# Moving the front of the next RWKV lane four places later inside the lane before it

## The chip, the cores and the metric

The kernel runs on one core of one Trainium2 chip. The metric is device time in microseconds (us), the median of several executions. Two executions are told apart when they differ by more than about 0.2%, some 4 us here.

## What is computed

One inference step of a two-layer backbone for 128 context tokens and 256 latent tokens, all in float32. Each layer is a mixer (one input projection whose columns feed a short convolution, a windowed attention with 8 query heads, and a bidirectional RWKV-7 time mixing with 4 heads; then an output projection) and a mixture of experts (top 2 of 32). The change touches the order of the mixer's work alone. Its RWKV part is a linear recurrence in each direction:

```python
def step(s, inp):
    r_t, w_t, k_t, v_t, a_t, b_t = inp
    sa = jnp.einsum('bhvk,bhk->bhv', s, a_t)
    s = (s * w_t[:, :, None, :] + sa[..., None] * b_t[:, :, None, :]
         + v_t[..., None] * k_t[:, :, None, :])
    return s, jnp.einsum('bhvk,bhk->bhv', s, r_t)
```

The decays w, the rates a and the normalised keys that enter it are computed beforehand from the projected tokens.

## The kernel before

Each layer is a mixer stage (`mixer_stage`) followed by rounds of experts, whose weights are streamed from HBM. The experts' first weights are requested when the mixer's last input of the output projection is ready (`mix_ready`), so what the mixer saves or loses is passed on to the end of the run.

**Engines.** Every engine runs its own program in order and waits on semaphores: TensorE (PE in the profile) multiplies, VectorE (DVE) and ScalarE (ACT) empty the PSUM banks and do the elementwise work, GpSimd (POOL) multiplies masks. ScalarE holds one table of functions at a time; sigmoid, exponential and square root lie in different tables, and a change of table is an instruction of its own (ACT_TABLE_LOAD).

**Lanes.** The RWKV part is worked off as four lanes, one for each direction and pair of heads: lanes 0 and 1 are forward, lanes 2 and 3 backward. A lane solves its recurrence in blocks: `scores` (products of the decayed operands, L591, evacuated by VectorE through a mask at L1333), seven `level` steps that double the solved block size, and a `solve` of nine steps (for each of three tiles "rhs", "sa" and "out"). One level is: first products on TensorE (L628, L624 for the last), copies by ScalarE (T1, L1094), second products (L648/L650, L643), additions by VectorE (L1374, L1367), and the next level needs those additions and a mask by GpSimd (L965). The solve runs L674/L675 (rhs), L682 (sa), L689 to L702 (out) on TensorE with a ScalarE copy (L1106) between them; VectorE makes the seed of the third rhs (L1411 to L1423).

**Slots.** Behind `scores`, behind each level and behind each solve step there is one place for other work, here called slot 0, slots 1 to 7 and slots 8 to 16. `lane(l, fill)` in `in_turn` puts one entry of `fill` into each slot. All engines walk the same list, so the order of every engine's program follows from it. What fills the slots of lanes 1 and 2:

- `att()`, the next unit of attention. Three kinds follow each other: values of one unit with the scores of the next (TensorE L798, L770, L774; VectorE reductions L1471 and three short operations L1473 to L1475; ScalarE exponentials L1126), scale (VectorE L1481 to L1484, waits for the exponentials), and turn (TensorE transposes L785, waits for the scaled values; ScalarE copies L1138). The list runs out behind slot 10 of lane 2.
- `front(l + 1, k)`, k = 0 to 8, the front of the next lane. Step 0: four shifts of keys and values by VectorE (L1248), the LoRA products on TensorE (L559 only for the first lane of a direction, so in lane 1 and not in lane 2; L568 for both), a tanh and a copy of L559's result (L1048, L1049), a sigmoid each for decay and rate (L1063, L1066). Step 1: two shifts, the scan of decays and two operations behind it (L1280 to L1282), a square (L1071), token-major values (L580, copy L1073). Step 2: two exponentials (L1076, L1077) and L1288. Step 3: a sum over each head (L574) and its square root (L1080). Steps 4 to 7, VectorE alone: L1291 and half a reciprocal; the other half and L1295; three products L1298 to L1300; the decayed operands L1312 to L1317. Step 8: L574 for the bonus, transposes L580 that wait for step 7, copies L1084, VectorE L1324 and L1325.
- `out(j)`, one column block of the output projection (TensorE L746, VectorE L1506); it needs all of attention.

The next lane's `scores` need step 7. Lane 0's slots hold input projections and the front of lane 1 and are not changed; lane 3 has no front to do, only `out`.

Of the kernel before, what the change touches and what calls it, by code (L numbers as in the profile page):

```python
# [74 lines left out]
def build(nc, a, o):  # L75

    ctx = ExitStack()
    with ctx:
# [273 lines left out]
        FRONT = 9  # L352
        SOLVE = ("rhs", "sa", "out")

        def in_turn(do):

            def lane(l, fill):  # L360

                fill = list(fill)

                def next_fill():
                    for step in (fill.pop(0) if fill else ()):
                        do(*step)

                do("scores", l)
                next_fill()
                for lev in range(LEVELS):  # L370
                    do("level", l, lev)
                    next_fill()
                for n in range(TILES):
                    for step in SOLVE:
                        do("solve", l, n, step)
                        next_fill()
                assert not fill

            def front(l, k):
                return [("front", l, k)] if k < FRONT else []  # L380


            units = [[("att_scores", 0)]]
            for u in range(len(UNITS)):
                units += [[("att_scale", u)], [("att_turn", u)], [("att_values", u)]]
                if u + 1 < len(UNITS):
                    units[-1].append(("att_scores", u + 1))
            units.reverse()

            def att():  # L390
                return units.pop() if units else []

            def out(j):
                return [("out_part", 0, j)]

            for k, steps in enumerate(((0,), (1,), (2,), (3, 4), (5, 6), (7,))):
                do("project", IN_ORDER[5 + k // 2], k % 2)
                for step in steps:
                    do("front", 0, step)
                if k % 2:  # L400
                    do("mod_with", 5 + k // 2)
            do("front", 0, 8)
            do("mod_done")
            inputs = [[("project", u, j)] for u in IN_ORDER[8:] for j in range(2)]
            lane(0, [[("short_conv",)], inputs[0]] + [inputs[k + 1] + front(1, k) for k in range(5)] +
                 [front(1, 5), front(1, 6), front(1, 7), front(1, 8) + [("att_inputs", 0)], [("att_inputs", 1)],
                  [("att_inputs", 2)], [("shift_inputs", 1)], att(), att(), att()])
            lane(1, [att() + front(2, k) for k in range(17)])
            lane(2, [att() + front(3, k) for k in range(11)] + [out(0), [], out(1)])
            lane(3, [out(2)] + [[]] * LEVELS + [out(3), [], out(4), [], out(5)])  # L410
            assert not units

# [26 lines left out]
        def mixer_stage(layer):  # L439
# [10 lines left out]
            with nc.Block() as block:  # L450
                @block.tensor
                def _(pe):
# [336 lines left out]
                    def att_values(u):  # L789
# [5 lines left out]
                        for k, kt in enumerate(keys(q)):  # L795
                            for i in range(len(hs)):
# [8 lines left out]
                             "mod_done": lambda: mod_turn(QUADS - 1), "short_conv": lambda: None,  # L805
                             "mod_with": mod_with, "shift_inputs": lambda d: None}
                    in_turn(lambda what, *which: steps[what](*which))


# [162 lines left out]
                def _(act):  # L972
# [161 lines left out]
                    def att_turn(u):  # L1134
                        n_ = 4 if UNITS[u][0] == 0 else 3
                        for i, name in enumerate([f"pt{u}_0", f"pt{u}_1"][:1 if n_ == 4 else 2]):
# [6 lines left out]
                             "mod_done": lambda: None, "short_conv": lambda: None, "shift_inputs": lambda d: None,  # L1143
                             "mod_with": lambda k: None}
                    in_turn(lambda what, *which: steps[what](*which))

                    for c in range(2):
# [23 lines left out]
                def _(dve):  # L1171
# [330 lines left out]
                    def out_part(part, j):  # L1502

                        b = pr.filled(dve, f"out{part}_{j}")
                        for st, (cols, _) in enumerate(STREAMS):
# [4 lines left out]
                            else:  # L1510
# [7 lines left out]
                             "shift_inputs": z_inputs,  # L1518
                             "mod_with": lambda k: [mod_part_copy(m) for m in MOD_WITH[k]]}
                    in_turn(lambda what, *which: steps[what](*which))  # L1520


# [559 lines left out]
```

How the kernel before makes its waits and increments, by code:

```python
            def step(self, ins, hold=True):  # L272
                self.n += 1
                ins.then_inc(self.s, 1)
                if hold:
                    self.eng.wait_ge(self.s, self.n)
# [1 line left out]
            def sig(self, ins, name, hold=True):  # L278
                self.counts[name] = self.counts.get(name, 0) + 1
                ins.then_inc(sem(name), 1)
                if hold:
                    self.eng.wait_ge(sem(name), self.counts[name])
# [13 lines left out]
            def open(self, pe, name, b=None):  # L296
                if b is None:
                    b = self.banks[self.n % len(self.banks)]
                    self.n += 1
                if self.count.get(b):
                    pe.wait_ge(sem(f"bank_emptied{b}"), self.count[b])
                self.count[b] = self.count.get(b, 0) + 1
                self.place[name] = (b, self.count[b])
                return bank[b]
# [4 lines left out]
            def filled(self, eng, name):  # L309
                b, n = self.place[name]
                eng.wait_ge(sem(f"bank_filled{b}"), n)
                return bank[b]
# [1 line left out]
            def copied(self, eng, name):  # L314
                b, n = self.place[name]
                eng.wait_ge(sem(f"bank_emptied{b}"), n)
# [134 lines left out]
                @block.tensor  # L451
# [3 lines left out]
                    def piece(n):  # L455
                        pe.wait_ge(sem(f"piece_loaded{n % 2}"), 16 * (n // 2 + 1))
                        return stream[n % 2]
# [93 lines left out]
                    if not layer:
                        pe.wait_ge(sem("masks_loaded"), 16)
```

## Time and profile before

| | |
|---|---|
| median of 3 executions | 1972.54 us (1968.68 to 1972.6) |
| profiled execution, its own time | 1966.48 us |
| its span, first to last instruction | 1964.6 us |
| mean granted TensorE clock | 0.95 |
| PE busy | 1719.7 us (88%) |
| DVE busy | 597.3 us (30%) |
| ACT busy | 311.4 us (16%) |
| POOL busy | 176.3 us (9%) |
| DMA | 520.78 MB, mean 265 GB/s |

Busy times are shares of the whole span, over stages with different limits, so they don't say what bounds a stage. The profiled execution's own time is 1.9 us longer than its span; the rest of the text adds changes to that execution and carries them over to the median. Line numbers (L628) are those of the listing above.

### The profile page before, as it was taken

To read this page: it belongs to the slowest core of one execution; us is meant where nothing else is said; L and a number is where in the kernel's file an instruction comes from. 1 tells how busy PE (TensorE), PEld (TensorE's weight loads), DVE (VectorE), ACT (ScalarE), POOL (GpSimd) and SP (SyncE) were. 2 spreads that over 40 slices of the span, in tenths; PEclk is the share of its full clock that TensorE was granted. 3 is DMA by queue.
4 is the path that set the end of the run, shared out by engine and by line. 5 is a ranking of instruction groups with operands and counts; after the bars stand their busy time and mean duration, and the time that the engine had idled before them with its cause. 6 is when DMAs were issued, how large, how long until landed. Compare 5 with 4: busy or idle time off the path is not lost. (4 is left out here: it accounts for less than half of the span.)

```text
span 1964.6 us, 27172 instructions
## 1 busy us (share of the span) xinstructions
PE 1719.7 (88%) x11028; PEld 932.3 (47%) x11028; DVE 597.3 (30%) x1519; ACT 311.4 (16%) x694; POOL 176.3 (9%) x275
## 2 busy tenths in 40 slices
PE   6998776898899999999889986778888999999996
PEld 3555565664344344344345554666544344344343
DVE  2125666545110110110121536575441111011012
ACT  2021233113100000000011123331121000000001
POOL 0003022110100000000000111133010000000000
PEclk9999889998999999999989998889999999999998
DMA  8653000015999999999946330000359999999996
GB/s 353 257 215 103 17 2 2 17 39 220 384 435 429 433 430 430 434 429 434 382 156 238 150 119 1 2 2 18 134 230 404 430 432 430 433 431 432 430 430 259
DMA packets 35942, 520.78 MB, mean 265 GB/s; under 512 B 4240, under 2 KB 6416, under 8 KB 14608
## 3 DMA queue, kind: packets, MB, share of 16 engines
q1 hardware_dynamic: 31968, 511.24, 62.2%
q0 software_dynamic: 1728, 6.29, 0.8%
q10 hardware_dynamic: 2160, 2.03, 0.3%
q8 instruction: 62, 1.02, 0.2%
q14 instruction: 24, 0.20, 0.0%
HBM read 504.87 MB, written 14.68 MB: 264 GB/s over the span
## 5 line engine op out<-in xcount | busy, mean ns | idle before, releaser
L1726 PE MATMUL bank<-arena 128*64 128x512 f32 x2048 | 467.9, 609 | 48.8 <-DMA arena<-in_exp_w 45.8
L1726 PEld LDWEIGHTS bank<-arena 128*64 128x64 f32 x2048 | 162.9, 139 | 346.4 <-issue 344.7
L540 PE MATMUL bank<-arena 128*128 128x385 f32 x704 | 242.4, 501 | 3.6 <-ACT arena L1010 3.6
L1758 PE MATMUL bank<-arena 128*64 128x512 f32 x1024 | 228.4, 598 | 1.1 <-DVE arena L1847 1.1
L1845 DVE TENSOR_TENSOR arena<-arena,bank 128x512 f32<-128x512 f32 x32 | 22.0, 688 | 564.3 <-ACT arena L1870 564.3
L540 PEld LDWEIGHTS bank<-arena 128*128 128x128 f32 x704 | 134.7, 195 | 100.5 <-issue 14.4
L965 POOL TENSOR_TENSOR arena<-arena,const 128x256 f32<-128x256 f32 x168 | 123.6, 759 | 654.7 <-DVE arena L1333 522.7
L1733 PE MATMUL bank<-arena 128*128 128x384 f32 (+2 forms) x768 | 179.9, 384 | 1.4 <-ACT arena L1874 1.4
L1733 PEld LDWEIGHTS bank<-arena 128*128 128x128 f32 x768 | 120.9, 190 | 58.0 <-issue 24.3
L1758 PEld LDWEIGHTS bank<-arena 128*64 128x64 f32 x1024 | 71.0, 136 | 135.7 <-issue 135.7
L1905 POOL COPY arena<-arena 128x512 f32 x60 | 36.9, 615 | 821.5 <-PE bank L1726 766.3
L1870 ACT ACTIVATE arena<-bank 128x512 f32<-128x512 f32 x32 | 19.1, 597 | 496.5 <-PE bank L1726 496.5
L746 PE MATMUL bank<-arena 128*128 128x384 f32 x256 | 86.2, 488 | 3.3 <-DVE arena L1534 3.3
L1374 DVE TENSOR_TENSOR arena<-arena,bank 128x192 f32<-128x192 f32 x160 | 54.1, 353 | 97.5 <-PE bank L648 91.9
L648 PE MATMUL bank<-arena 64*64 64x64 f32 x960 | 51.1, 250 | 36.0 <-ACT arena L1094 36.0
L472 PE MATMUL bank<-arena,scond 128*32 128x256 f32 x768 | 53.1, 414 | 16.6 <-DMA const<-in_const 10.2
L1849 DVE COPY arena<-bank 128x512 f32<-128x512 f32 x32 | 22.1, 691 | 145.2 <-PE bank L1758 145.2
L746 PEld LDWEIGHTS bank<-arena 128*128 128x128 f32 x256 | 47.3, 189 | 36.5 <-DVE arena L1534 4.6
L628 PE MATMUL bank<-arena 64*64 64x64 f32 x960 | 45.2, 241 | 18.4 <-issue 10.9
L648 PEld LDWEIGHTS bank<-arena 64*64 64x64 f32 x960 | 42.6, 162 | 38.3 <-ACT arena L1094 38.2
L1874 ACT ACTIVATE arena<-bank 128x512 f32<-128x512 f32 x32 | 19.1, 597 | 212.0 <-PE bank L1758 212.0
L628 PEld LDWEIGHTS bank<-arena 64*64 64x64 f32 x960 | 38.3, 151 | 29.9 <-issue 19.7
(281 smaller groups left out, 1633.3 us busy)
## 6 DMA issues: line engine op xcount, KB each, us to landing
arena<-in_exp_w SPq DMA_DIRECT2D x96, 4096.0 KB, 20.2
arena<-in_w_mod SPq DMA_DIRECT2D x40, 1024.0 KB, 6.4
arena<-in_w_in SPq DMA_DIRECT2D x22, 1024.0 KB, 8.6
arena<-in_w_again SPq DMA_DIRECT2D x4, 4096.0 KB, 21.4
xrows<-arena SPq DMA_DIRECT2D x24, 256.0 KB, 6.2
arena<-in_w_out SPq DMA_DIRECT2D x8, 768.0 KB, 4.3
arena<-xrows SPq DMA_DIRECT2D x12, 512.0 KB, 6.2
arena<-in_w_rest SPq DMA_DIRECT2D x2, 1024.0 KB, 4.7
```

The lines of the kernel that those rows point to most:

```text
L472: last = mm(b[32 * g:32 * g + 32, 0:UC], scond[:, c, :], w[:, c % 2, g, :], start=(c == 0), stop=(c == KC - 1))
L540: last = mm(b[:, 0:W - 2], w[:, c, j * P:(j + 1) * P], hT[:, c, 1:W - 1], start=(c == 0), stop=(c == KC - 1))
L628: last = mm(b[h, col], Nl[lev % 2][h, i, h], Xd[h, i, :] if lev else ident[h, h], start=True, stop=True)
L648: last = mm(b[h, col], XTd[h, i, :], T1[h, i, :], start=True, stop=True)
L746: last = mm(b[:, 0:T], w[:, c - chunks[0], col:col + P], mixT[:, c, :], start=(c == chunks[0]), stop=(c == chunks[-1]))
L965: ins = g.tensor_tensor(Nl[lev % 2][:, 2 * t:2 * t + 2, :], G[:, t, :, 0, 0, :], m, ALU.mult)
L1374: L.free(tt(x[:, ii, :], x[:, ii, :], b[:, 0:3 * HD].rearrange("p (i q) -> p i q", i=3), ALU.add), pr, name, hold=False)
L1726: last = mm(b[HALF[j], :], Xg[:, c, j, :], unit[2 * m + j][:, c * DE:(c + 1) * DE], start=(c == 0), stop=(c == KC - 1))
L1733: mm(bank[bk][:, col:col + n], yg[:, c * P:(c + 1) * P], WselT[:, t0:t0 + n], start=False, stop=True, skip_group_check=True)
L1758: last = mm(b[HALF[j], :], hidT[:, f_, j, :], unit[4 + j][:, lo:lo + 512], start=(f_ == 0), stop=(f_ == FC - 1))
L1849: v.tensor_copy(yg[:, 512:], bB[:, :]).then_inc(sem("b_emptied"), 1)
L1905: g.tensor_copy(Xg[:, :, j, :], Xr[:, :, bass.ds(first, SLOTS)]).then_inc(sem("xg_ready"), 1)
```

## The change

Two lists in `in_turn` are rewritten. In lanes 1 and 2 the nine steps of the next lane's front leave slots 0 to 8 and take slots 4 to 12. Attention units keep their slots (lane 2's list runs out behind slot 10 as before). In lane 2 the first two column blocks of the output projection move from slots 11 and 13 to slots 14 and 16.

```diff
--- before.py
+++ after.py
@@ -405,8 +405,8 @@
             lane(0, [[("short_conv",)], inputs[0]] + [inputs[k + 1] + front(1, k) for k in range(5)] +
                  [front(1, 5), front(1, 6), front(1, 7), front(1, 8) + [("att_inputs", 0)], [("att_inputs", 1)],
                   [("att_inputs", 2)], [("shift_inputs", 1)], att(), att(), att()])
-            lane(1, [att() + front(2, k) for k in range(17)])
-            lane(2, [att() + front(3, k) for k in range(11)] + [out(0), [], out(1)])
+            lane(1, [att() for _ in range(4)] + [att() + front(2, k) for k in range(FRONT)] + [att() for _ in range(4)])
+            lane(2, [att() for _ in range(4)] + [att() + front(3, k) for k in range(FRONT)] + [[], out(0), [], out(1)])
             lane(3, [out(2)] + [[]] * LEVELS + [out(3), [], out(4), [], out(5)])
             assert not units
```

TensorE, lane 1, from the attention values of slot 0 on (L798, L764). Before:

```order
L798 MATMUL bank<-arena 64x128 x4
L764 MATMUL bank<-arena 128x128 x4
L559 MATMUL bank<-arena 128x384 x2
L568 MATMUL bank<-arena 128x384 x2
L628 MATMUL bank<-const,arena 64x64 x12
L580 MATMUL bank<-const,arena 128x128 x3
L628 MATMUL bank<-arena 64x64 x12
```

Now:

```order
L798 MATMUL bank<-arena 64x128 x4
L764 MATMUL bank<-arena 128x128 x4
L628 MATMUL bank<-const,arena 64x64 x12
L628 MATMUL bank<-arena 64x64 x12
L648 MATMUL bank<-arena 64x64 x6
L650 MATMUL bank<-arena 64x64 x6
L648 MATMUL bank<-arena 64x64 x6
L650 MATMUL bank<-arena 64x64 x6
L785 MATMUL bank<-const,arena 128x128 x4
```

The LoRA products (L559, L568) and the value transposes (L580) leave the first two levels; the levels and the attention turn (L785) close up.

ScalarE, lane 2, from the attention copies L1138 behind level 5 to the first copies of the solve (L1106). Before:

```order
L1138 ACTIVATE arena<-bank 128x384 x2
L1094 ACTIVATE arena<-bank 64x192 x2
L1126 ACTIVATE arena<-bank,arena 128x384 x2
L1132 ACTIVATE arena<-arena 128x2
L1106 ACTIVATE arena<-bank 128x128
L1084 ACTIVATE arena<-bank 128x384 x2
```

Now:

```order
L1138 ACTIVATE arena<-bank 128x384 x2
L1076 ACT_TABLE_LOAD
L1076 ACTIVATE arena<-arena 128x387
L1077 ACTIVATE arena<-arena 128x387
L1094 ACTIVATE arena<-bank 64x192 x2
L1126 ACTIVATE arena<-bank,arena 128x384 x2
L1132 ACTIVATE arena<-arena 128x2
L1080 ACT_TABLE_LOAD
L1080 ACTIVATE arena<-bank 128x384
L1106 ACTIVATE arena<-bank 128x128 x2
```

Two changes of function table and the work of steps 2 and 3 now stand between these copies; in the list before they stood behind slots 0 to 3.

TensorE, lane 2, from the last two of the four rhs products (L674, L675) of the solve's second tile on. Before:

```order
L674 MATMUL bank<-arena 128x128
L675 MATMUL bank<-arena 128x128
L746 MATMUL bank<-arena 128x384 x6
L682 MATMUL bank<-arena 128x128 x2
L689 MATMUL bank<-arena 64x64 x2
L692 MATMUL bank<-arena 64x64 x2
L697 MATMUL bank<-arena 128x128
L699 MATMUL bank<-arena 64x128 x2
L702 MATMUL bank<-arena 64x128 x2
L746 MATMUL bank<-arena 128x384 x6
L674 MATMUL bank<-arena 128x128
L675 MATMUL bank<-arena 128x128
```

Now:

```order
L674 MATMUL bank<-arena 128x128
L675 MATMUL bank<-arena 128x128
L682 MATMUL bank<-arena 128x128 x2
L574 MATMUL bank<-arena,const 128x384
L580 MATMUL bank<-const,arena 128x128 x6
L689 MATMUL bank<-arena 64x64 x2
L692 MATMUL bank<-arena 64x64 x2
L697 MATMUL bank<-arena 128x128
L699 MATMUL bank<-arena 64x128 x2
L702 MATMUL bank<-arena 64x128 x2
L674 MATMUL bank<-arena 128x128
L675 MATMUL bank<-arena 128x128
```

The products of step 8 (L574, L580) stand where the first output block (L746) stood, and both output blocks are past this stretch. GpSimd's and SyncE's programs are unchanged, and no DMA is issued at another place of its queue.

## Rows read from the trace of the kernel before

**Rows 1.** page, part 2: busy tenths in 40 equal slices

```profile
DVE  2125666545110110110121536575441111011012
...
DMA  8653000015999999999946330000359999999996
```

**Rows 2.** windows: stretch, us, busy us (instructions) by engine, PEclk, DMA, GB/s

```profile
233.50:309.58 76.08, 55.15 (x670) 42.78 (x670) 48.79 (x127) 26.95 (x72) 15.37 (x21) 0.88 0.01 1
309.58:379.38 69.80, 52.15 (x647) 40.22 (x645) 46.20 (x117) 23.05 (x59) 15.35 (x21) 0.93 0.04 12
379.38:428.20 48.82, 42.77 (x558) 32.19 (x556) 20.41 (x56) 6.69 (x19) 14.85 (x21) 0.97 0.12 40
1200.49:1349.28 148.79, 111.43 (x1316) 86.82 (x1315) 94.59 (x243) 50.03 (x131) 30.68 (x42) 0.84 0.02 6
237.03:262.13 25.10, 15.74 (x202) 12.10 (x200) 17.72 (x40) 9.93 (x24) 10.46 (x15) 0.80 0.00 1
262.13:278.72 16.59, 12.24 (x244) 10.23 (x240) 10.00 (x26) 6.83 (x16) 4.46 (x6) 0.90 0.01 2
278.72:290.43 11.71, 8.71 (x70) 6.94 (x67) 10.13 (x31) 3.99 (x13) 0.00 (x0) 0.85 0.01 2
359.79:365.65 5.86, 5.43 (x49) 4.74 (x47) 2.81 (x8) 1.90 (x5) 0.00 (x0) 0.71 0.02 4
```

**Rows 3.** timeline, PE, lane 1: start, us, instruction, [idle before <-releaser]

```profile
244.44 2.70 PE L568 MATMUL bank<-arena 128*128 128x384 f32 x4 [4.62 <-ACT arena L1049]
247.07 1.38 PE L628 MATMUL bank<-const,arena 64*64 64x64 f32 x24
...
258.31 1.53 PE L628 MATMUL bank<-arena 64*64 64x64 f32 x24 [2.99 <-issue]
...
276.19 1.05 PE L628 MATMUL bank<-arena 64*64 64x64 f32 x24 [0.94 <-POOL arena L965]
...
296.82 0.88 PE L785 MATMUL bank<-const,arena 128*128 128x128 f32 x6 [2.11 <-DVE arena L1484]
```

**Rows 4.** timeline, POOL, lane 1, layer 0: the masks of levels 0 and 1

```profile
238.95 2.91 POOL L965 TENSOR_TENSOR arena<-arena,const 128x256 f32<-128x256 f32 x4 [0.46 <-DVE arena L1333]
```

**Rows 5.** windows, DVE: step 1; sum of steps 4 to 7; L1248 alone

```profile
253.66:257.55 3.89, 3.82 (x6) 0.83 0.00 0
...
sum 8.03, DVE 7.91; mean DVE 1.98
...
241.92:243.33 1.41, 1.40 (x4) 1.00 0.00 0
253.66:255.35 1.69, 1.68 (x2) 0.62 0.00 0
```

**Rows 6.** timeline, PE, lane 3, layer 0: first products of levels 4 and 5

```profile
398.31 1.19 PE L628 MATMUL bank<-arena 64*64 64x64 f32 x24
...
400.73 1.19 PE L628 MATMUL bank<-arena 64*64 64x64 f32 x24
```

**Rows 7.** timeline, ACT, lanes 1 and 2: table loads, a sigmoid, a root

```profile
245.94 1.28 ACT L1063 ACT_TABLE_LOAD   x1 [1.55 <-PE bank L568]
247.24 0.58 ACT L1063 ACTIVATE arena<-bank,par 128x384 f32<-128x384 f32 x1
...
335.49 1.28 ACT L1080 ACT_TABLE_LOAD   x1
336.79 0.49 ACT L1080 ACTIVATE arena<-bank 128x384 f32<-128x384 f32 x1
```

**Rows 8.** timeline, PE, lane 2, layer 0

```profile
317.33 0.91 PE L628 MATMUL bank<-const,arena 64*64 64x64 f32 x24 [0.54 <-POOL arena L965]
...
327.76 0.91 PE L648 MATMUL bank<-arena 64*64 64x64 f32 x12 [5.00 <-ACT arena L1094]
...
337.55 0.56 PE L648 MATMUL bank<-arena 64*64 64x64 f32 x12 [1.16 <-ACT arena L1094]
...
359.07 0.88 PE L580 MATMUL bank<-const,arena 128*128 128x128 f32 x6 [2.53 <-DVE arena L1317]
```

## Prediction

> **What bounds the kernel now.** I read the slices of the span first, then windows cut at the starts of the lanes, then the timelines of TensorE, VectorE, ScalarE and GpSimd inside lanes 1 and 2. In the slices [rows 1] two long stretches have DMA at 9 tenths: the experts, bound by their weights. Between them lie two stretches with DMA at 0, the RWKV lanes. The experts' first load waits for the mixer, so a microsecond won in the lanes is won at the end. Lane 1 takes 76.08 us, lane 2 69.80, lane 3 48.82 [rows 2]; layer 1's lanes 1 and 2 take 148.79 together against 145.88 in layer 0, so each term below counts twice. In lane 1 TensorE is busy 55 of 76 us, VectorE 49, ScalarE 27: no engine is the bound, the chain level by level is. Undisturbed, a level takes 2.42 us (398.31 to 400.73, [rows 6]), seven of them some 17 us; the rest of a lane is its scores, its solve and what the slots put between the steps.
>
> **The change, lane 1.** All figures here assume full clock where TensorE isn't said to be slow.
>
> Slots 0 to 2 lose front steps 0 to 2. Step 0 now makes TensorE wait 4.62 us for ScalarE's two copies, which stand behind late exponentials, and then runs 2.70 us of LoRA products; level 0 starts at 247.07 [rows 3]. Without it level 0 waits only for its mask, the first of the four at 238.95 of 0.73 each, until 239.7 [rows 4]: **7.3 us gone**. Step 1 is 3.89 us of VectorE in front of level 1's additions, with GpSimd's masks beside it (a shift of 0.85 there against 0.35 alone, [rows 5]); level 2 then waits 2.99 us and more behind the attention turn [rows 3]: **3.9 gone**, all of the block, since the additions stand right behind it. Step 2 lies beside that wait: 0. So slots 0 to 3, now 25.10 us [rows 2], shrink by 11.2 to some 14.
>
> Step 0 comes back in slot 4, where ScalarE has nothing late in its queue: first product about 1.5, the two copies about 1.1, second product 1.46 (2.70 is at the low clock), and a table load and two sigmoids (1.28 and 0.58 each, [rows 7]), of which some 1.0 sticks out in front of the level's copies; less the 0.35 that the next level would have waited anyway: **+4.7**. Step 1 in slot 5 has no scaling beside it, and GpSimd is done with the masks: 2.5 of VectorE beside 2.4 of a level, a square and a copy on ScalarE: **+0.8**. Step 3 leaves slot 3: a product of 0.75 and a load plus a root of 1.8 between exponentials and level copies [rows 7], **-2.4**. Step 4 leaves slot 4, where its 2.2 of VectorE [rows 5] delays level 5 by the 0.94 shown [rows 3] and a little: **-1.2**. Without step 3's product GpSimd's mask starts earlier and meets attention's three short VectorE operations of slot 3; at the 0.5 more that each shift beside GpSimd shows [rows 5], less one that escapes: **+1.0**. Slots 3 to 6, now 16.59 [rows 2], grow by 2.9.
>
> Steps 2 and 3 in slots 6 and 7: two exponentials of some 0.5 behind attention's own, **+1.0**; the table load runs while ScalarE waits and the product lies in a wait of the solve, **+0.2**; step 8's 2.0 leave slot 8. Slots 6 to 9, now 11.71 [rows 2], shrink by 0.8. In the solve step 5 (2.0 us, a quarter of the 8.03 of steps 4 to 7, [rows 5]) outlasts attention's exponentials by 1.0, so the turn that waits 2.11 us [rows 3] waits 3.1: **+1.0**. Steps 6 and 7 run while the turn and the next scores do: 0. Step 8 puts 1.5 of products in front of the third tile and VectorE's bonus in front of its seed: **+0.6**.
>
> Lane 1: -11.2 + 2.9 - 0.8 + 1.6 = **-7.5**.
>
> **Lane 2.** Step 0 costs almost nothing in slot 0 now, since level 0 waits 0.54 us for its mask even so [rows 8]; its shifts delay level 0's additions by 0.8. Step 1's square and copy stand between exponentials and level copies (part of the 5.00 us wait [rows 8]); both together -2.3. Step 3: a product and a load with root, the 1.16 us wait [rows 8]: -1.8. Slots 0 to 3: **-4.1**. In slot 4 step 0's load and sigmoids stand behind attention's exponentials, +2.2, while GpSimd's mask starts later and no longer slows the three short operations, -1.0: **+1.2**. Slots 5 and 6: step 1's VectorE block follows the scaling and step 2's table load and exponentials stand in front of the last level's copies, +2.4, step 5 leaves, -0.8: **+1.6**. Slot 7: step 8 with its 2.53 us wait [rows 8] leaves and step 3's root holds the first solve copy instead: **-1.6**.
>
> The solve's rest is where the change costs. Steps 4 to 7 now run one behind the other, 8.03 us [rows 5] plus 0.9 of the solve's own VectorE work, from the root on. TensorE meanwhile has the solve's work of 5.86 us [rows 2] and one product of 0.6; then step 8's transposes wait for step 7, about **2.3**, as they wait 2.53 now [rows 8]. Then 1.5 of step 8's products, and, as an estimate from waits of 0.94 to 2.11 like those in [rows 3], 0.9 more of the solve's own waits, which the output blocks used to cover. The blocks are only moved: **+4.7**.
>
> Lane 2: -4.1 + 1.2 + 1.6 - 1.6 + 4.7 = **+1.8**.
>
> **Clock.** The granted clock is 0.80 in slots 0 to 2 of lane 1 and 0.71 behind lane 2's 2.53 us wait [rows 2]; the two levels are 1.2 and 2.4 GHz. Behind the 5.00 us wait a product group takes 0.91, behind the 1.16 us wait 0.56 [rows 8]. After the change lane 1 still has four waits of 2.3 to 3.7 us (exponentials in slots 0, 3 and 6, the turn of slot 11) and lane 2 two new ones in the solve. If low clock follows each of them, at 1.3 us a time, lane 1 loses 5.4 and lane 2 2.8; if none, nothing. Before, waits of this length were followed by either. I take 2.0 and 0.7, nearer to none, as part of the low-clock time is in the rows that I reuse.
>
> The Trainium skill (TensorE: Matmul & The Clock Gate, "What's actually happening") says that the throttled state is the default and activity releases it; closing up the levels should thus raise the clock in slots 0 to 2, and by that rule lane 1 would be charged nothing and the sum would be -10.0 instead of the -6.0 below. The trace agrees as to the sign: 0.97 in lane 3 with few waits, 0.88 in lane 1 [rows 2].
>
> Sum: (-7.5 + 2.0) + (1.8 + 0.7) = -3.0 per layer, **-6.0 us** for both. The profiled execution, 1966.48 us, would become 1960.5; the median of the runs stands 6.1 above that execution, and the same difference on 1972.54 gives **1966.5 us**. About 0.2%, 3.9 us, can be told from no change.
>
> **Rivals.**
> 1. Full clock throughout: -7.5 + 1.8 = -5.7 per layer, 1972.5 - 11.4 = **1961.1**. For it: the levels close up. Against: four waits stay. If the transposes of step 8 didn't wait in lane 2 either, 2.3 per layer more, 1956.5.
> 2. Slower, by the low clock: the full charge, -7.5 + 5.4 + 1.8 + 2.8 = +2.5 per layer, **1977.5**. Its place is TensorE behind the waits named above; the point from which it decides is a charge of 5.7 us per layer. For it: 0.71 behind a wait of 2.53 us. Against: the 2.11 us wait in [rows 3] is followed by a turn at 0.88, the full rate.
> 3. The freed slots fill up again: attention's exponentials are queued on ScalarE in front of the level copies (that is the 5.00 us wait), and with the front gone their wait may be the next bound, so that step 1 or the wait of step 0 in lane 1 is given back only in part. With 2.5 us per layer less won: -0.5, **1971.5**.
> 4. A pause behind each table load: after the change four loads stand in front of something that is waited for (sigmoid in both lanes, exponential and root in lane 2). A pause as long as the load, 1.28 each, would add 5.1 per layer, -3.0 + 5.1 = +2.1: **1976.7**. Against it: the load at 335.49 ends at 336.77 and the root starts at 336.79 [rows 7]. The Trainium skill (ScalarE: Activation LUTs, "What ACT_TABLE_LOAD costs") gives a switch about 1283 ns and a drain of about 1380 ns besides; by that page the four would add an estimated 5.5 us per layer and the change would lose. The trace shows the first figure and no drain.
>
> That the change does not do what it says is excluded by the order of the instructions: the steps are where the lists put them, and DMA queues and GpSimd are as before.
>
> **Chances.** Forecast 0.38, rival 1 0.18, rival 2 0.18, rival 3 0.22, rival 4 0.04. Faster by over 0.2%: most of the forecast and all of rival 1, 0.51. Within: rival 3, the forecast's upper edge and a milder rival 2, 0.30. Slower: rivals 2 and 4, 0.19. The range runs from 1957, rival 1 with its addition, to 1977.5, rival 2 in full; the forecast's own is 1962 to 1970.
>
> **What would show it.** Right: from slot 0's values to slot 3's in lane 1 about 14 to 16 us instead of 25.10, no wait of L568 over 1.5 us, level 2 without its 2.99 us wait; lane 1 near 70, lane 2 near 72; in lane 2 L580 waits about 2.3 us for L1317 and ScalarE's loads stand in front of L1094. Wrong: lane 1 over 74 us, or lane 2 over 75; a clock in lane 1 below 0.88; lane 3 or the experts changed in length, which nothing here explains.

## The result and the profile after

The changed kernel is slower: 1975.53 us (median of 17 executions, 1969.32 to 1979.13) against 1968.64 (17 executions, 1962.97 to 1973.64), ratio 1.0033, 95% interval 1.0025 to 1.0042. That is 6.9 us more; the forecast was 6.0 us less (1966.5, counted from the 1972.54 of three executions). The profiled execution has a span of 1972.7 us against 1964.6 and a mean granted clock of 0.945 against 0.950.

The lanes of the changed kernel, cut at the first product of each `scores` as in [rows 2]: lanes 1, 2 and 3 of layer 0, then lanes 1 and 2 of layer 1. The columns are those of [rows 2].

```profile
236.10:311.16 75.06, 56.19 (x671) 43.61 (x670) 48.34 (x127) 26.57 (x72) 14.90 (x21) 0.84 0.01 1
311.16:387.26 76.10, 55.59 (x647) 42.34 (x645) 42.84 (x116) 21.93 (x58) 15.05 (x21) 0.87 0.00 1
387.26:436.08 48.82, 42.37 (x548) 31.00 (x547) 20.85 (x57) 5.63 (x18) 14.85 (x21) 0.97 0.16 55
1207.87:1282.08 74.21, 55.30 (x671) 43.10 (x670) 48.30 (x127) 26.50 (x72) 14.89 (x21) 0.86 0.00 1
1282.08:1357.63 75.55, 58.09 (x647) 43.92 (x646) 42.59 (x116) 22.04 (x58) 15.06 (x21) 0.84 0.01 2
```

Lane 1 is 1.0 us shorter in layer 0 (76.08 before), lane 2 is 6.3 longer (69.80). Over both layers lanes 1 and 2 grew by 6.2 us (5.3 in layer 0, 1.0 in layer 1), about the loss that the medians show (6.9). Lane 3 is 48.82 as before. Look at lane 2's TensorE column: 55.59 us busy against 52.15 in [rows 2], with the same 647 instructions. The same work takes TensorE longer, at a clock of 0.87 against 0.93. In lane 1 the clock went from 0.88 to 0.84, although TensorE is idle for 18.9 us of it and was for 20.9.

The next view is windows of the changed kernel cut at attention's value products: lane 1, slots 0 to 3, 3 to 6, 6 to 9, and 9 to its end; lane 2, its start to slot 4, slots 4 to 7, 7 to its end; last, the part of that end that closes with slot 10's value products.

```profile
240.52:255.52 15.00, 10.09 (x191) 8.78 (x189) 12.16 (x30) 3.50 (x14) 9.31 (x14) 0.77 0.01 2
255.52:275.24 19.72, 13.64 (x253) 10.32 (x249) 11.64 (x32) 9.00 (x21) 4.85 (x7) 1.00 0.01 2
275.24:287.50 12.26, 9.08 (x64) 7.26 (x61) 7.28 (x21) 5.73 (x14) 0.00 (x0) 0.72 0.01 2
287.50:311.16 23.66, 18.96 (x150) 13.86 (x149) 15.21 (x43) 7.74 (x22) 0.00 (x0) 0.86 0.00 1
311.16:336.69 25.53, 16.92 (x298) 14.18 (x296) 16.44 (x45) 6.13 (x20) 12.09 (x18) 0.87 0.01 2
336.69:355.16 18.47, 13.02 (x206) 10.41 (x202) 11.25 (x33) 9.29 (x21) 2.96 (x4) 0.91 0.00 1
355.16:387.26 32.10, 25.65 (x150) 17.75 (x148) 15.15 (x40) 6.52 (x17) 0.00 (x0) 0.84 0.00 1
355.16:368.97 13.81, 10.23 (x67) 7.70 (x65) 7.88 (x20) 4.53 (x11) 0.00 (x0) 0.64 0.00 1
```

Three of these stretches have their counterpart in [rows 2]; the other five, in the kernel before:

```profile
290.43:309.58 19.15, 14.93 (x141) 10.95 (x141) 9.04 (x31) 5.59 (x20) 0.00 (x0) 1.00 0.01 1
309.58:339.10 29.52, 20.01 (x308) 16.23 (x306) 22.30 (x55) 14.45 (x31) 13.26 (x18) 0.88 0.01 2
339.10:353.08 13.98, 9.90 (x197) 8.22 (x194) 12.19 (x28) 3.95 (x13) 2.10 (x3) 1.00 0.01 1
353.08:379.38 26.30, 22.24 (x148) 15.77 (x146) 11.71 (x36) 4.64 (x15) 0.00 (x0) 0.94 0.08 29
353.08:364.65 11.57, 8.61 (x72) 6.59 (x70) 8.66 (x26) 3.53 (x11) 0.00 (x0) 0.85 0.01 2
```

Slots 0 to 3 of lane 1 shrank by 10.1 us as planned. What came in beyond the forecast lies, for the most part, where the clock fell: lane 1's slots 6 to 9 at 0.72 (0.85 before) and its solve at 0.86 (1.00), lane 2's slots 4 to 7 at 0.91 (1.00) and its end at 0.84 (0.94).

The timeline of TensorE in the changed kernel shows what stands ahead of these stretches. Lane 1 first, then lane 2:

```profile
261.73 0.56 PE L648 MATMUL bank<-arena 64*64 64x64 f32 x12 [3.22 <-ACT arena L1094]
...
281.63 1.54 PE L643 MATMUL bank<-arena 64*64 64x64 f32 x12 [3.18 <-ACT arena L1094]
...
288.31 0.92 PE L770 MATMUL bank<-arena 64*128 64x384 f32 x4
...
294.84 1.54 PE L785 MATMUL bank<-const,arena 128*128 128x128 f32 x6 [3.06 <-DVE arena L1484]
...
298.64 1.65 PE L770 MATMUL bank<-arena 64*128 64x384 f32 x4
...
354.32 0.91 PE L643 MATMUL bank<-arena 64*64 64x64 f32 x12 [2.17 <-ACT arena L1094]
...
356.36 1.65 PE L770 MATMUL bank<-arena 64*128 64x384 f32 x4
...
363.78 1.22 PE L682 MATMUL bank<-arena 128*128 128x128 f32 x4 [3.58 <-ACT arena L1106]
364.79 1.49 PE L785 MATMUL bank<-const,arena 128*128 128x128 f32 x6
...
373.04 0.88 PE L580 MATMUL bank<-const,arena 128*128 128x128 f32 x6 [1.10 <-DVE arena L1317]
```

The same group of products, L770, takes 0.92 us at 288.31, 1.65 after the 3.06 us wait and 1.65 again after the 2.17 us wait. L785 takes 1.54 where it took 0.88 [rows 3]. The solve's turn waits 3.06 us, forecast 3.1 and 2.11 before; behind that the clock is half where it was full before. The windows from this turn (L785) to the end of the next scores (L774) show what that costs, the kernel before first:

```profile
296.82:300.66 3.84, 3.61 (x30) 2.61 (x30) 0.41 (x2) 1.05 (x3) 0.00 (x0) 1.00 0.02 4
294.84:301.07 6.23, 6.23 (x30) 4.60 (x31) 3.82 (x11) 1.26 (x3) 0.00 (x0) 0.52 0.01 3
```

The same 30 instructions take 2.4 us longer, over half of the 4.5 us by which lane 1 grew behind slot 9. In lane 2 the solve now has a wait of 3.58 us for its first copy (L1106).

### The profile page after: what moved, and what is told of

The parts are those of the page before. It is cut to its first block and busy times, and to the rows that moved or that the text cites. A ratio compares the mean times of both kernels' runs of the same rounds, so it can differ in the third digit from the quotient of the medians.

```text
span 1972.7 us, 27170 instructions
## 1 busy us (share of the span) xinstructions
PE 1729.4 (88%) x11028; PEld 935.1 (47%) x11028; DVE 589.5 (30%) x1519; ACT 305.8 (16%) x690; POOL 174.7 (9%) x275
## 5 line engine op out<-in xcount | busy, mean ns | idle before, releaser
L746 PE MATMUL bank<-arena 128*128 128x384 f32 x256 | 87.8, 496 | 3.0 <-DVE arena L1534 3.0
L648 PE MATMUL bank<-arena 64*64 64x64 f32 x960 | 47.7, 238 | 34.7 <-ACT arena L1094 34.1
L746 PEld LDWEIGHTS bank<-arena 128*128 128x128 f32 x256 | 48.2, 193 | 37.0 <-DVE arena L1534 4.2
L1849 DVE COPY arena<-bank 128x512 f32<-128x512 f32 x32 | 22.1, 691 | 143.7 <-PE bank L1758 143.7
L648 PEld LDWEIGHTS bank<-arena 64*64 64x64 f32 x960 | 39.2, 150 | 38.2 <-ACT arena L1094 38.2
L628 PE MATMUL bank<-arena 64*64 64x64 f32 x960 | 42.7, 235 | 13.4 <-issue 8.7
L1847 DVE COPY arena<-bank 128x512 f32<-128x512 f32 x32 | 22.1, 691 | 95.9 <-PE bank L1739 95.9
```

Source lines behind the costliest of these rows:

```text
L628: last = mm(b[h, col], Nl[lev % 2][h, i, h], Xd[h, i, :] if lev else ident[h, h], start=True, stop=True)
L648: last = mm(b[h, col], XTd[h, i, :], T1[h, i, :], start=True, stop=True)
L746: last = mm(b[:, 0:T], w[:, c - chunks[0], col:col + P], mixT[:, c, :], start=(c == chunks[0]), stop=(c == chunks[-1]))
L1847: v.tensor_copy(hidT.rearrange("p f j s -> p (f j s)"), bB[:, :]).then_inc(sem("b_emptied"), 1)
```

## The experiments

Each kernel ran in five rounds beside the kernel before on the same chip, the kernels on three chips in all, so they are compared by their ratios to the kernel before, with 95% intervals. First the lanes of all kernels, cut at the same places in their traces, as means of the two layers of one profiled execution each. Lane 0, whose order none of these kernels changes, takes 87.36 to 90.34 us in these profiles, so a difference of 1 or 2 us between two lanes of the table settles nothing by itself.

| kernel | lane 1, us | lane 2, us | ratio to before |
|---|---|---|---|
| before | 77.08 | 70.26 | 1 |
| changed | 74.64 | 75.83 | 1.0033 [1.0025, 1.0042] |
| lane1_only | 73.69 | 69.20 | 0.9971 [0.9960, 0.9981] |
| lane2_only | 77.91 | 75.76 | 1.0057 [1.0044, 1.0069] |
| out_cover | 74.53 | 73.20 | 1.0002 [0.9992, 1.0012] |
| keep_after | 70.36 | 71.44 | 0.9951 [0.9934, 0.9969] |
| keep_before | 73.41 | 67.54 | 0.9932 [0.9917, 0.9947] |
| keep_lane1 | 70.51 | 67.46 | 0.9917 [0.9898, 0.9935] |
| keep_out | 70.13 | 68.69 | 0.9907 [0.9892, 0.9922] |
| keep_four | 71.23 | 73.77 | 0.9977 [0.9966, 0.9989] |
| keep_few | 72.08 | 75.29 | 0.9987 [0.9978, 0.9996] |
| keep_many | 71.44 | 73.98 | 0.9951 [0.9934, 0.9969] |
| keep_two | 70.35 | 71.26 | 0.9926 [0.9910, 0.9941] |

**One lane at a time.** The first two kernels make half of the change each.

```diff
--- changed
+++ lane1_only
-            lane(2, [att() for _ in range(4)] + [att() + front(3, k) for k in range(FRONT)] + [[], out(0), [], out(1)])
+            lane(2, [att() + front(3, k) for k in range(11)] + [out(0), [], out(1)])
--- changed
+++ lane2_only
-            lane(1, [att() for _ in range(4)] + [att() + front(2, k) for k in range(FRONT)] + [att() for _ in range(4)])
+            lane(1, [att() + front(2, k) for k in range(17)])
```

Expected of lane1_only:

> Front late in lane 1 alone, lane 2 as before. The traces give lane 1 -1.0 us in layer 0 and -3.9 in layer 1. If the two lanes are separate, about -5 us in all, ratio 0.9975, with lane 2 near 70 us. If lane 1's gain is only passed on to lane 2's first waits, 0 and lane 2 near 72. My forecast for lane 1 (-5.5 per layer) would give -11.

Expected of lane2_only:

> Front late in lane 2 alone, lane 1 as before. The traces give lane 2 +6.3 and +4.8: about +11 us, ratio 1.0056, if the lanes are separate. My forecast for lane 2 (+2.5 per layer) would give +5.

Measured: 0.9971 and 1.0057. Lane 1's half wins 5.7 us, lane 2's half loses 11.2, and the two add up to the whole change. So each lane can be explained by itself.

**The output blocks.** This kernel keeps the changed order, but moves lane 2's two output blocks back to slots 11 and 13, where they stand between a rhs and the copy that the next products wait for.

```diff
--- changed
+++ out_cover
-            lane(2, [att() for _ in range(4)] + [att() + front(3, k) for k in range(FRONT)] + [[], out(0), [], out(1)])
+            lane(2, [att() for _ in range(4)] + [att() + front(3, k) for k in range(7)] +
+                 [front(3, 7) + out(0), front(3, 8), out(1), [], [], []])
```

> The changed kernel with the two output blocks of lane 2 back in slots 11 and 13. Theory A (low clock behind the waits in front of the solve and in its first tile) expects no more than 1 to 2 us per layer back, since the slow stretch, slots 7 to 10, is untouched: ratio about 1.002. Theory B (the vector chain of steps 4 to 7 and the lost cover cost lane 2 most of its loss) expects the whole loss of the solve's end, 3 to 4 us per layer: ratio about 1.000.

Measured: 1.0002, as theory B has it, 6 us less than the changed kernel. TensorE's timeline in the end of lane 2 shows why (lines stand one further down here: L747 is the output block, L675 the rhs, L683 the sa):

```profile
369.76 0.39 PE L676 MATMUL bank<-arena 128*128 128x128 f32 x2
369.98 4.05 PE L747 MATMUL bank<-arena 128*128 128x384 f32 x12
373.86 0.61 PE L683 MATMUL bank<-arena 128*128 128x128 f32 x4
374.31 0.81 PE L575 MATMUL bank<-arena,const 128*128 128x384 f32 x2
374.96 0.82 PE L581 MATMUL bank<-const,arena 128*128 128x128 f32 x6
```

The wait of 1.10 us for the decayed operands and one of 0.37 are gone, since the block runs meanwhile; the second block covers the 1.03 us of the third tile's seed. Everything up to 369 us is as in the changed kernel, its low clock too, so this gain is waiting time and not clock.

**Holding the clock.** The disputed term is the low clock behind the waits. A wait itself cannot be taken away without its reason, so this kernel gives TensorE something to do in it: 7 products of the identity with itself (128x128, into a free bank, used by nothing; the trace shows each as two MATMULs) at seven waits, behind the first products of levels 3 and 6 in lane 1 and of levels 1, 4 and 6 in lane 2, and behind one rhs in each.

```diff
--- changed
+++ keep_after
+                    def keep(name, n):
+
+                        b = pr.open(pe, name)
+                        for _ in range(n):
+                            last = mm(b[:, 0:P], ident, ident, start=True, stop=True)
+                        pr.close(last, name)
+                        mm(b[:, 0:P], ident, ident, start=True, stop=True)\
+                            .then_inc(sem(f"bank_emptied{pr.place[name][0]}"), 1)
+
                     def front(l, k):
...
                             pr.close(last, f"t1_{l}_{lev}_{half}")
+                        if (l, lev) in ((1, 3), (1, 6), (2, 1), (2, 4), (2, 6)):
+                            keep(f"keep_{l}_{lev}", 6)
...
                             pr.close(last, f"rhs{l}_{t}")
+                            if (l, n_) in ((1, 1), (2, 0)):
+                                keep(f"keep_solve_{l}_{n_}", 6)
```

> The changed kernel with seven small products more in each of seven TensorE waits of 2 to 4 us (lane 1: levels 3 and 6, behind the second rhs; lane 2: levels 1, 4 and 6, behind the first rhs); their results are not used. Theory A expects the granted clock of lanes 1 and 2 to rise from 0.84 to 0.87 to over 0.93 and each lane to lose about 3 us: some -8 us against the changed kernel, ratio to before about 0.999. Theory B expects the clock may rise but the time stays within 2 us of the changed kernel or grows, 1.003 to 1.006.

Measured: 0.9951, a larger gain than either theory gave: from 1.0033 it is 0.82%, 16 us, won by giving TensorE more work. Lanes 1 and 2 of layer 0 in this kernel:

```profile
234.10:304.16 70.06, 55.92 (x712) 44.33 (x711) 48.05 (x127) 26.30 (x72) 14.89 (x21) 0.92 0.01 2
304.16:374.98 70.82, 58.37 (x704) 45.00 (x702) 42.66 (x116) 21.82 (x58) 15.19 (x21) 0.95 0.01 2
```

Lane 1 of layer 0 executes 41 more instructions on TensorE than the changed kernel (712 against 671) and is busy no longer (55.92 us against 56.19), with a mean clock of 0.92 instead of 0.84. The solve of lane 1 in its timeline (the products are L600 and L602; the turn is L798 here, the scores of attention L783):

```profile
287.05 1.50 PE L600 MATMUL bank<-const 128*128 128x128 f32 x12
288.39 0.39 PE L602 MATMUL bank<-const 128*128 128x128 f32 x2
290.28 0.88 PE L798 MATMUL bank<-const,arena 128*128 128x128 f32 x6 [1.50 <-DVE arena L1497]
...
292.64 0.92 PE L783 MATMUL bank<-arena 64*128 64x384 f32 x4
```

The turn still starts 3.2 us after the last rhs; but TensorE stands still for 1.50 us of it instead of 3.06, and the turn then takes 0.88 instead of 1.54, the scores 0.92 instead of 1.65.

**The same in the kernel before.** This tells whether the low clock belongs to the change. The products stand at eight long waits of the old order: between the two LoRA products, in front of L580, in front of level 2 of lane 1, and behind first products of levels and a rhs as above.

```diff
--- before
+++ keep_before
                                 lora1(LANES[l][0])
+                            if l in (2,):
+                                keep(f"keep_lora_{l}", 6)
                             lora2(l)
...
+                            if l in (3,):
+                                keep(f"keep_tok_{l}", 6)
                             token_major(l, "tokb", rn, "decayed_ready")
...
+                        if (l, lev) in ((1, 2),):
+                            keep(f"keep_start_{l}_{lev}", 6)
                         pe.wait_ge(sem("level_ready"), l * LEVELS + lev + 1)
...
+                        if (l, lev) in ((1, 3), (1, 6), (2, 1), (2, 4)):
+                            keep(f"keep_{l}_{lev}", 6)
...
+                            if (l, n_) in ((1, 1),):
+                                keep(f"keep_solve_{l}_{n_}", 6)
```

> The kernel before with the same small unused products (7 of 128x128 each) in its own eight long TensorE waits of lanes 1 and 2: between the two LoRA products (4.62 us), in front of level 2 of lane 1 (2.99), behind the first products of levels 3 and 6 of lane 1 and levels 1 and 4 of lane 2, behind the second rhs of lane 1, in front of the transposes L580 in lane 2. Theory A (the new order is worth about 11 us when the clock is held, and the changed kernel lost because its waits lower the clock more): the old order gains only what its own low clock costs, ratio 0.996 to 0.999 (1961 to 1967 us), and stays above the 0.9951 of the changed kernel with the products. Theory B (the products help every order alike and the change itself costs 7 us): 18 us less than the kernel before, ratio 0.991 (1950 us).

Measured: 0.9932, between the two theories. The old order loses clock too, 0.68% or 13 us for both layers; the new one loses 16. Lanes 1 and 2 of layer 0:

```profile
234.14:307.26 73.12, 59.55 (x741) 46.78 (x740) 48.64 (x127) 26.84 (x72) 15.39 (x21) 0.95 0.01 2
307.26:373.35 66.09, 53.46 (x689) 41.41 (x688) 46.12 (x117) 22.94 (x59) 15.45 (x21) 1.00 0.04 12
```

With products in both kernels the change shortens lane 1 by 3.05 us per layer (73.41 to 70.36) and lengthens lane 2 by 3.90 (67.54 to 71.44). So theory A fails: with products in both, the new order is not worth 11 us. Whether it still loses is not settled. The lanes say 0.85 us per layer (1.67 in layer 0, 0.04 in layer 1); the ratios say 0.19%, with an uncertainty of about as much (0.23%, from the two intervals); the medians of the two kernels, each against the kernel before beside it, are equal (0.9942 and 0.9941). The clock is not the same in both either: 0.92 to 0.95 in the lanes of keep_after, 0.93 to 1.00 here, and only this kernel has products in slots 0 to 2 of lane 1. Without products the loss is clear, 0.33%.

**Where the low clock costs.** Four of the seven places:

```diff
--- keep_after
+++ keep_four
-                        if (l, lev) in ((1, 3), (1, 6), (2, 1), (2, 4), (2, 6)):
+                        if (l, lev) in ((1, 6), (2, 6)):
```

> The changed kernel with the products at four of the seven places: behind the first products of the last level and behind one rhs, in each lane. Theory A (a wait lowers the clock of the work right behind it, and no more): lane 1 wins its slots 6 to 9 and its solve (12.26 to 11.27, 23.66 to 21.22), lane 2 its solve (32.1 to 29.3), 6.2 per layer: ratio 0.9970 (1963 us). Theory B (the clock falls at the first long wait of a lane and the later ones follow from it): under half of the gain, 0.9990 or above.

Measured: 0.9977, near theory A's 0.9970 and under theory B's 0.9990. Lane 1 gets back 3.4 of the 4.3 us that all places give, lane 2 2.1 of 4.4: most of lane 1's loss is behind its last level and its second rhs, in lane 2 the levels have a part.

**Fewer and more products.** 3 and 15 of them at the same seven places:

```diff
--- keep_after
+++ keep_few
-                            keep(f"keep_{l}_{lev}", 6)
+                            keep(f"keep_{l}_{lev}", 2)
...
-                                keep(f"keep_solve_{l}_{n_}", 6)
+                                keep(f"keep_solve_{l}_{n_}", 2)
```

keep_many has 14 in these places.

> The changed kernel with 3 unused products instead of 7 at the same seven places, some 0.8 us of work in waits of 2.2 to 4.1 us. Theory A (what counts is how long TensorE stands still, and over 2 us of it are left): half of the gain of the 7 products or less, ratio 0.999 to 1.002. Theory B (any work inside the wait holds the clock): the whole gain, 0.995.

> The changed kernel with 15 unused products at the same seven places, some 4.1 us of work, longer than most of the waits. Theory A (7 products already hold the clock where it counts): no clock left to win, and the products stick out of the waits by 0.5 to 1 us at 14 places, so about 7 to 10 us above the run with 7: ratio 0.999 to 1.000. Theory B (the granted clock is still 0.92 and 0.95 in the two lanes, and the rest of the waits is what lowers it): 0.995 or below in spite of the longer work.

Measured: 0.9987 for 3 products, a little over half of the gain of 7 and so just past theory A, and 0.9951 for 15, as theory B has it. The profiled execution of keep_few is the slowest of its twelve (1972.14 us, their median 1967.09), so its lanes in the table are long. Lane 2 of layer 0 with 15 products:

```profile
308.12:382.06 73.94, 64.29 (x767) 50.98 (x765) 42.55 (x116) 21.91 (x58) 15.24 (x21) 0.98 0.01 1
```

Lane 2's clock rises further, from 0.95 to 0.98, but its products stick out of the waits, and it is 3.1 us longer than with 7. This profiled execution too is the slowest of that kernel's (1965.62, the median of the six 1961.00), so its lanes and its ratio cannot be set against each other to the microsecond: whether 15 are as good as 7 stays open.

**Better versions.** Three kernels put the pieces together: lane1_only with products at its own waits, out_cover with the seven places of keep_after, and the changed kernel with the seven places, lane 2's front only two places later and its output blocks at slots 11 and 13. The function `keep` stands in all three as in keep_after; the first two cuts leave it out.

```diff
--- lane1_only
+++ keep_lane1
+                            if l in (3,):
+                                keep(f"keep_tok_{l}", 6)
                             token_major(l, "tokb", rn, "decayed_ready")
...
+                        if (l, lev) in ((1, 3), (1, 6), (2, 1), (2, 4)):
+                            keep(f"keep_{l}_{lev}", 6)
...
+                            if (l, n_) in ((1, 1),):
+                                keep(f"keep_solve_{l}_{n_}", 6)
--- out_cover
+++ keep_out
+                        if (l, lev) in ((1, 3), (1, 6), (2, 1), (2, 4), (2, 6)):
+                            keep(f"keep_{l}_{lev}", 6)
...
+                            if (l, n_) in ((1, 1), (2, 0)):
+                                keep(f"keep_solve_{l}_{n_}", 6)
--- keep_after
+++ keep_two
-            lane(2, [att() for _ in range(4)] + [att() + front(3, k) for k in range(FRONT)] + [[], out(0), [], out(1)])
+            lane(2, [att() for _ in range(2)] + [att() + front(3, k) for k in range(FRONT)] + [out(0), [], out(1)])
```

> The late front in lane 1 alone, with the products in its waits (levels 3 and 6 and the second rhs) and in those of the old lane 2 (levels 1 and 4, in front of L580). Theory A (each wait charges its own lane): lane 1 goes from 74.40 and 72.97 to the 70.1 and 70.7 of the run with all products, 6.6 us, and the old lane 2 wins 0 to 2: ratio 0.992 to 0.994 (1953 to 1956 us), below both kernels. Theory B (what lane 1 wins is lost again in the old lane 2, whose waits stay): 0.996 to 0.997, no better than without products.

> The changed kernel with the products and with the two output blocks of lane 2 back at slots 11 and 13. Theory A (the blocks cover waits of the solve, the products hold the clock: two separate costs): the two gains add, 0.9951 - 0.0031 = 0.992 (1953 us). Theory B (the blocks won only by holding the clock): no more than the products alone, 0.995.

> The changed kernel with the products, lane 2's front two places later instead of four, and its output blocks at slots 11 and 13 as in the kernel before. Theory A (lane 2's front is best where it was; with the clock held four places cost 3.9 per layer, 2.75 of them through the blocks): two places cost up to 1.2 per layer against the old lane 2, ratio 0.991 to 0.993. Theory B (the first two places give lane 2 the shorter levels without the longer solve): 0.989 or below, the fastest of all.

Measured: 0.9917, 0.9907 and 0.9926, all under both kernels and each near its theory A (keep_out 0.0013 lower). Clock and covered waits add: against keep_after the blocks win 0.44% here, against the changed kernel 0.31%. Lanes 1 and 2 of layer 0 in keep_out, the fastest median of all, 1949.34 us:

```profile
234.25:304.40 70.15, 56.03 (x712) 44.44 (x711) 48.08 (x127) 26.26 (x72) 14.88 (x21) 0.92 0.01 2
304.40:372.09 67.69, 55.28 (x704) 43.06 (x702) 42.91 (x117) 21.79 (x58) 15.21 (x21) 1.00 0.04 12
```

The intervals of the three overlap, and each of them that of keep_before (0.9917 to 0.9947): which is best is not settled, nor whether a late front beats the old order with products. One sign speaks for the late front in lane 1 alone: the four kernels that have it with products at all three places of that lane take 70.1 to 70.5 us for lane 1, and keep_before takes 73.41.

## Why the prediction was wrong

The forecast's sum, stretch by stretch in layer 0, beside what the changed kernel shows and what it shows with the products (changes against the kernel before, in us; the windows of keep_after are cut at the same products):

| stretch | forecast, no clock charge | changed | keep_after |
|---|---|---|---|
| lane 1, start to slot 0 | 0 | +0.9 | -0.1 |
| slots 0 to 3 | -11.2 | -10.1 | -10.7 |
| slots 3 to 6 | +2.9 | +3.1 | +3.1 |
| slots 6 to 9 | -0.8 | +0.6 | -0.4 |
| slot 9 to the end | +1.6 | +4.5 | +2.1 |
| lane 2, start to slot 4 | -4.1 | -4.0 | -5.4 |
| slots 4 to 7 | +2.8 | +4.5 | +3.4 |
| slot 7 to the end | +3.1 | +5.8 | +3.0 |
| sum | -5.7 | +5.3 | -5.0 |

The first line is not the change: up to slot 0 lane 1 takes 3.53 us in layer 0 and 4.43 in layer 1 of the kernel before, and 4.42 and 3.52 in the changed kernel. Layer 1 as a whole grew by 1.0 us only, from a kernel before that takes 2.9 more there (148.79 against 145.88), so the size of the loss is taken from the means of both layers below.

Four of these stretches as keep_after shows them (slots 6 to 9 and 9 to the end of lane 1, slots 4 to 7 and 7 to the end of lane 2), and last slots 7 to 10 of lane 2:

```profile
271.67:282.94 11.27, 9.84 (x78) 8.06 (x75) 7.21 (x21) 5.74 (x14) 0.00 (x0) 0.85 0.01 2
282.94:304.16 21.22, 17.80 (x163) 13.45 (x162) 15.12 (x43) 7.53 (x22) 0.00 (x0) 1.00 0.00 1
...
328.24:345.64 17.40, 15.20 (x234) 12.41 (x230) 11.24 (x33) 9.29 (x21) 2.97 (x4) 1.00 0.01 2
345.64:374.98 29.34, 24.76 (x165) 17.70 (x163) 15.07 (x40) 6.40 (x17) 0.00 (x0) 0.94 0.00 1
345.64:356.68 11.04, 8.88 (x80) 7.21 (x78) 7.79 (x20) 4.42 (x11) 0.00 (x0) 0.90 0.00 0
```

**The step that failed is the clock: "I take 2.0 and 0.7, nearer to none".** Rival 2, the full charge of 5.4 and 2.8, to which a chance of 0.18 was given, had the size. With the products lane 1 is 4.3 us shorter and lane 2 4.4 (means of both layers, from the table of lanes): 8.7 per layer, where 2.7 was charged and 8.2 was the full charge. The clock was not full even then (0.92 and 0.95 in layer 0), so 8.7 is what these products give back and not all that the low clock cost. In lane 2 even the upper bound was too low: it charged only the solve, but slots 4 to 7 went from 1.00 to 0.91 as well. -5.5 (the lanes of keep_after against the kernel before, mean of both layers) and +8.7 give the +3.1 per layer that the lanes show; rival 2 said +2.5, 1977.5 us.

The reason given for the low charge, "part of the low-clock time is in the rows that I reuse", had a counterpart that was overlooked: rows that were long by the low clock (L568 at 2.70, the levels of slots 0 to 2 at 0.80) were also taken out of the path and counted as won. The kernel before wins 6.4 us per layer when products hold its clock (147.34 to 140.95 for both lanes), which is as much as the -5.7 that the reordering seemed worth. A sum that takes the old order with its loss and the new one nearly without makes a reordering look good; with products in both, no gain shows.

The Trainium skill (TensorE: Matmul & The Clock Gate, "What's actually happening") was read to mean that closing up the levels lifts the clock, and by that rule lane 1 should have been charged nothing. The trace does not agree: slots 0 to 3 went from 0.80 to 0.77 and lane 1 from 0.88 to 0.84. The same page ("HAM oscillation — how this bites in real kernels") says of another kernel that each DMA wait between its short stretches of products makes the next stretch start throttled. Here the waits are for other engines; the 1.54 us of L643 and L785 agree, the 0.56 of L648 behind 3.22 us does not.

**The other terms.** Slots 0 to 3 of lane 1: right, within 1.1 us; L568 waits 1.09 us and level 2 has lost its 2.99. Slots 3 to 6: right. Steps 5 to 7 in lane 1's solve: the turn's wait, 3.1 forecast, is 3.06. **Lane 2's solve**: +3.1 forecast, +3.0 with the products, and that agreement is luck: slots 7 to 10 were to win 1.6 us and won 0.5 (11.57 to 11.04; without the products they lost 2.2), the rest was to lose 4.7 and lost 3.6. L580 waits 1.10 us, not 2.3; the larger wait is the 3.58 us for the first solve copy, behind step 3's load and root on ScalarE, which the -1.6 had priced too low. ScalarE's timeline in lane 2 of the changed kernel:

```profile
351.82 1.28 ACT L1076 ACT_TABLE_LOAD   x1
353.11 0.53 ACT L1076 ACTIVATE arena<-arena 128x387 f32<-128x387 f32 x1
...
361.77 1.28 ACT L1080 ACT_TABLE_LOAD   x1
363.06 0.49 ACT L1080 ACTIVATE arena<-bank 128x384 f32<-128x384 f32 x1
363.45 0.27 ACT L1106 ACTIVATE arena<-bank 128x128 f32<-128x128 f32 x1
```

"The blocks are only moved" was right for their own time and too cheap for their cover: putting the blocks back wins 2.6 us in lane 2 (75.83 to 73.20), of which 1.1 is the wait of L580; the other 1.5 stand against the 0.9 estimated for the solve's own waits.

**The rivals.** 1, full clock throughout (1961.1): no; the clock fell in both lanes. 2: in size yes (+3.1 per layer, 2.5 said), but low clock did not follow each wait: of the four in lane 1 the 3.22 us of slot 3 was followed by full rate, and of the two in lane 2's solve the 1.10 us in front of L580. 3, freed slots that fill again: no, slots 0 to 3 gave up 10.1 of 11.2. 4, a pause behind the table loads: no, 0.01 us between load and function above. Of the observations named in advance as signs of a wrong forecast three came: lane 1 over 74 us, lane 2 over 75, clock in lane 1 below 0.88; lane 3 kept its 48.82 us.

## What to carry to other kernels

When steps are moved in a chain of small products, compare like with like: read the granted clock of the rows that are taken out, cost old and new order both at full clock, and charge each its own waits. Before a reordering is judged by its time, a few unused products in the longest waits show in one run about how much of it is clock, at least (3 of them in each wait won little more than half of what 7 won); here they won more (0.68% in the old order, 0.82% in the new) than the change could win or lose. Large independent blocks such as the output projection can cover a wait when they stand between a product and the copy that the next one waits for: here that was worth 2.6 us per layer.

## What was unexpected of the hardware

Two waits of the same length, in the same lane and both for a level's copies, were followed by different clocks: behind 3.22 us at 261.73 twelve products took 0.56 us, the full rate, and behind 3.18 us at 281.63 the products ran at the lower level until 287.5 (granted clock 0.52). Layer 1 of the same execution shows the same pair:

```profile
1232.01 0.56 PE L648 MATMUL bank<-arena 64*64 64x64 f32 x12 [3.22 <-ACT arena L1094]
...
1253.49 1.54 PE L643 MATMUL bank<-arena 64*64 64x64 f32 x12 [3.18 <-ACT arena L1094]
```

Before the change a turn behind 2.11 us ran at full rate [rows 3]; behind 2.17 us at 354.32 L643 still took 0.91, but the scores two groups later 1.65. The length of a wait alone did not tell which level, 1.2 or 2.4 GHz, follows.

How much work stood in the waits mattered: against the changed kernel 3 products in each won 0.46% by the ratios, 7 won 0.82%.
